# First chunk of x in three transfers, all x transfers contiguous in memory, and the first xBC block's split ahead of the first squares

## Chip, cores and metric

The kernel runs on all 8 cores of one Trainium2 chip. Each core works on its own eighth of the prompt and one of the eight sample requests. The metric is the device time of the slowest core in microseconds, as the median of several runs.

## What is computed

One step of a hybrid decoder layer. The part that matters here is its beginning:

```python
h = rmsnorm(x, w['norm1_g'])            # x * rsqrt(mean(x*x)) * g
proj = h @ w['w_in']                     # one combined projection, columns split among the mixers
a_uv, pool_in, qkv, f_raw, z, xbc, dt_raw, gate_raw = jnp.split(proj, split_points, axis=-1)
```

After it come four mixers (spatial gating, pooling, forgetting attention, a Mamba-2 scan), gated branches, the output projection, and a gated feed-forward block with a final RMSNorm.

## The kernel before

Tokens are columns and channels are partitions: x is held as 8 blocks of 128 channels. Every core projects all 1032 token columns (the 1024 that it may see, and its sample's tokens at both ends) onto keys, values and the xBC channels, in three **chunks** of 344 columns (`CHW`). Everything behind that is done on about 134 to 150 own columns.

The first projections are computed with split operands: a weight block W is cut on ScalarE into a rounded upper part (`w_hi`, `split_hi`, line 1024) and on VectorE into the rest (`w_lo`, `split_lo`, line 1322); x times the gain is cut in the same way, per 128-channel block k, into `h_hi` (`h_upper`, ScalarE, line 1033) and `h_lo` (`h_lower`, VectorE, line 1330). TensorE then makes three matmuls for each of the 8 blocks k (lines 563 to 565), 24 matmuls for one weight block and one chunk. The root mean square is not applied before the projection but to its result: ScalarE squares a chunk (`square`, line 1041, written into the space of `V`), GpSimd adds the 8 blocks up in three steps (`tree`, lines 1772, 1774, 1775), TensorE sums over partitions with a matrix of ones (line 589), ScalarE takes the root (line 1049) and VectorE the reciprocal (line 1336). Only then can an xBC result be scaled out of its PSUM buffer (line 1354); key results are copied out without it (line 1363).

The order on each engine is the order in which the program is written; engines meet only through semaphores. At the start:

- SyncE's queue issues: weight block k0, the vectors `pv`, chunk 0 of x in two halves, weight blocks k1, xbc0, xbc1, then chunks 1 and 2 of x in halves, then constants and further weights. A load of chunk 2 waits until chunk 0's `h_lo` and squares are done, because they share a buffer. All these loads go through one queue.
- TensorE first runs 28 warm-up matmuls on ones, then, chunk by chunk, the four blocks k0, k1, xbc0, xbc1. For chunk 0 it waits before each block for that block's `w_lo`, and before each k for `h_lo`. The sum of squares of chunk 0 stands behind xbc1 of chunk 0. Results go round three PSUM buffers (`ps_pj`), so a block starts only when the block three places before it has been copied out.
- VectorE: `w_lo` of k0, the eight `h_lo` of chunk 0, `w_lo` of k1, xbc0 and xbc1, then the copies of the two key results of chunk 0, the eight `h_lo` of chunk 1, the reciprocal for chunk 0, and the scaled copies of xbc0 and xbc1.

The host prepares x as one array `xT` of the form [128 partitions, 3 chunks, 8 blocks, 344 columns], so that one half of a chunk is, for each partition, a run of 4 x 344 x 4 = 5,504 bytes, and the next partition's run begins 3 x 8 x 344 x 4 = 33,024 bytes further on. A weight block of the stream is one piece of 512 KB, 4,096 bytes for each partition, without gaps.

Of the kernel before, what the change touches and what calls it, by code (L numbers as in the profile page):

```python
# [32 lines left out]
P = 128  # L33
D = 1024
KD = D // P
SEQ, NQ = 1024, 4
# [36 lines left out]
NCH = 3  # L73
CHW = FW // NCH
# [44 lines left out]
AHEAD = 5  # L119

HALF = KD // 2
FIRST = [("k", 0), ("k", 1), ("xbc", 0), ("xbc", 1)]

WARM_UP = 28
# [65 lines left out]
def proj_jobs():  # L190

    jobs = [g + (c,) for c in range(NCH) for g in FIRST]
    for g in GROUPS:
        if g in FIRST:
            pass
# [19 lines left out]
def decoder_layer(nc, a, o):  # L215
    top = ExitStack()

    def sb(scope, name, shape, dt=F32):
        return scope.enter_context(nc.sbuf_tensor(name, shape, dt))
# [3 lines left out]
    def sem(name):  # L223
        if name not in sems:
            sems[name] = top.enter_context(nc.semaphore(name))
        return sems[name]
# [96 lines left out]
    x_in = [sb(r2a, f"x_in{n}", [P, KD, CHW]) for n in range(2)]  # L323
# [100 lines left out]
    def raw_of(g):  # L424

        if GROUPS[g][0] == "v":
            return w_raw[:, 0:3, :, :].rearrange("p s k n -> p (s k n)")[:, 0:KD * VW].rearrange("p (k n) -> p k n", n=VW)
        return w_raw[:, RAW[g], :, :]
# [9 lines left out]
    def weights_split(eng, g):  # L438
        eng.wait_ge(sem("lo_ready"), SPLIT[GROUPS[g]] + 1)
# [23 lines left out]
    @block.sync  # L463
    def _(sp):
        def load_w(g):
            for before in RAW_BEFORE[g]:
                if GROUPS[before] in SPLIT:
                    weights_split(sp, before)
                else:
                    weights_used(sp, before)  # L470
            src = a["w_v"] if GROUPS[g] == ("v",) else a["wstream"][g - (g > GI["v",])]
            sp.dma_start(raw_of(g), src).then_inc(sem(f"ld_w{RAW[g]}"), 16)

        def load_x(c, part):

            if c >= 2 and part == 0:
                sp.wait_ge(sem("h_ready"), KD * (c - 1))
                sp.wait_ge(sem("sq_done"), c - 1)
            k = slice(part * HALF, (part + 1) * HALF)
            sp.dma_start(x_in[c % 2][:, k, :], a["xT"][:, c, k, :]).then_inc(sem(f"ld_x{c}_{part}"), 16)  # L480

        n_stored = [0]

        def store(dst, src):
            sp.dma_start(dst, src).then_inc(sem("stored"), 16)
            n_stored[0] += 1

        load_w(0)
        sp.dma_start(pv[:, :], a["pv"]).then_inc(sem("ld_pv"), 16)
        load_x(0, 0)  # L490
        load_x(0, 1)
        load_w(1)
        load_w(2)
        load_w(3)
        load_x(1, 0)
        load_x(1, 1)
        load_x(2, 0)
        load_x(2, 1)
        sp.dma_start(cst[:, :], a["cst"]).then_inc(sem("ld_cst"), 16)
        sp.wait_ge(sem("zeroed"), 3)  # L500
        sp.dma_start(c_ext[:, :, EP:EP + CV], a["x_hist"][:, 4:6, :]).then_inc(sem("ld_hist"), 16)
        sp.dma_start(p_ext[:, :, EP + 1:EP + 1 + PH], a["p_hist"]).then_inc(sem("ld_hist"), 16)
        sp.dma_start(x_hist[:, :, :], a["x_hist"]).then_inc(sem("ld_xh"), 16)
        sp.dma_start(wsT[:, :, :], a["wsT"]).then_inc(sem("ld_mix"), 16)
        sp.dma_start(cmb[:, :, :], a["cmb"]).then_inc(sem("ld_mix"), 16)
        sp.dma_start(pw[:, :, :], a["pw"]).then_inc(sem("ld_mix"), 16)
        sp.dma_start(f_hist[:, :, :], a["f_hist"]).then_inc(sem("ld_mix"), 16)

        for g in range(NG):
            for n in range(4 if g == 0 else g + AHEAD, min(g + AHEAD + 1, NG)):  # L510
                load_w(n)
            kind = GROUPS[g]
            if kind == ("z", 0):

                prj_filled(sp, ("va", 1))
                sp.dma_start(sel_in[:, :], a["sel"]).then_inc(sem("ld_sel"), 16)
            if g == GATE0:
                sp.dma_start(h0T[:, :, :], a["h0T"]).then_inc(sem("ld_h0"), 16)
                sp.dma_start(smask[:, :], a["smask"]).then_inc(sem("ld_mask"), 16)
            if g == GATE0 + 8:  # L520
                sp.wait_ge(sem("k_scaled"), 4)
                store(o["k"][:, :, 0:P], kT[:, :, SEQ - P:SEQ])
                store(o["k"][:, :, P:P + NQ], kT[:, :, KEYS - NQ:KEYS])
                prj_drained(sp, ("v", NSLOT - 1))
                prj_drained(sp, ("v", NSLOT))
                store(o["v"][0:P, :], V[:, NSLOT - 1, :])
                store(o["v"][P:P + NQ, :], V[0:NQ, NSLOT + NPG, :])
                sp.wait_ge(sem("fdt_done"), 1)
                store(o["logf"][0:P, :], fd[2][:, NSLOT - 1, 0:NH])
                store(o["logf"][P:P + NQ, :], fd[2][0:NQ, NSLOT, 0:NH])  # L530
                sp.wait_ge(sem("va_done"), 2)
                store(o["chunk_v"], va[:, :, VAW - NQ:VAW])
                for b in range(2):
                    prj_drained(sp, ("pool", b))
                store(o["pool"][:, :, 0, :], p_ext[:, :, EP - PH:EP])
                store(o["pool"][:, :, 1, :], p_ext[:, :, PW - PH:PW])
                sp.wait_ge(sem("x_stated"), 6)
                store(o["ssd_conv"], x_state[:, :, :, :])
            if g == RESIDUAL_AT:

                sp.wait_ge(sem("ssd_y"), 2)
                sp.wait_ge(sem("ssd_st"), NSLOT)
                aux_filled(sp, ("hs",))
                sp.dma_start(x1[:, :, :], a["x_own"][:, :, BEFORE:]).then_inc(sem("ld_res"), 16)
            if g == STATE_AT:
                sp.wait_ge(sem("st_prompt"), NH)
                sp.wait_ge(sem("st_sample"), NH - 1)
                aux_drained(sp, ("hs",))
                store(o["ssd"], st_out[:, :, :, :])
        sp.wait_ge(sem("f_stated"), 2)  # L550
        store(o["ffn_conv"], f_state[:, :, :, :])
        sp.wait_ge(sem("y_out"), 1)
        store(o["y"][:, 0:Y_DVE, :], h2[:, 0:Y_DVE, :])
        sp.wait_ge(sem("stored_last"), 16)
        sp.wait_ge(sem("stored"), 16 * n_stored[0])
# [3 lines left out]
    def _(pe):  # L559
# [42 lines left out]
        def first_blocks():  # L602

            for c in range(NCH):
                for kind in FIRST:
                    if c == 0:
# [347 lines left out]
        for g, kind in enumerate(GROUPS):  # L954
            if kind not in SPLIT:
                weights_loaded(pe, g)
            elif kind not in FIRST:
                weights_split(pe, g)
            if kind == FIRST[0]:
                first_blocks()  # L960
            elif kind in FIRST:
                pass
# [43 lines left out]
    def _(act_e):  # L1006
# [12 lines left out]
        def split_hi(kind):  # L1019
            g = GI[kind]  # L1020
            weights_loaded(act_e, g)
            if kind in PART_AFTER:
                weights_used(act_e, GI[PART_AFTER[kind]])
            sig(sc.activation(part_of(w_hi, g), raw_of(g), ACT.Copy), "hi_ready")  # L1024

        def h_upper(c):

            x = x_chunk(c)[0]
            lo, hi = CHUNKS[c]
            for k in range(KD):  # L1030
                if k % HALF == 0:
                    act_e.wait_ge(sem(f"ld_x{c}_{k // HALF}"), 16)
                sig(sc.activation(h_hi[:, k, lo:hi], x[:, k, :], ACT.Copy, scale=vec("g1", k)), "h_hi_done")

        def square(c):
            x = x_chunk(c)[0]
            for part in range(2):
                act_e.wait_ge(sem(f"ld_x{c}_{part}"), 16)
            if c >= 1:
                act_e.wait_ge(sem("sq_halved"), c)  # L1040
            sig(sc.activation(sq[:, :, 0:x.shape[2]], x, ACT.Square), "sq_done")
# [193 lines left out]
        act_e.wait_ge(sem("ld_pv"), 16)  # L1235
        h_upper(0)
        split_hi(("k", 1))
        square(0)
        split_hi(("xbc", 0))
        split_hi(("xbc", 1))  # L1240
        h_upper(1)
        square(1)
# [509 lines left out]
    def _(gp):  # L1752
# [24 lines left out]
        def own_small():  # L1777

            gp.wait_ge(sem("r_done"), NCH)
            for part in range(2):  # L1780
                gp.wait_ge(sem(f"ld_x{NCH - 1}_{part}"), 16)
            gain = pv[:, PV["g1"]:PV["g1"] + KD].unsqueeze(2)
            for at, of in OWN_PARTS[0:2]:
                shape = [P, KD, at.stop - at.start]
                r = r_row[:, L0 + of.start:L0 + of.stop].unsqueeze(1).to_broadcast(shape)
                run(g_.tensor_tensor(h_own[:, :, at], X_LAST[:, :, of], r, ALU.mult))
                sig(g_.tensor_tensor(h_own[:, :, at], h_own[:, :, at], gain.to_broadcast(shape), ALU.mult), "h_small")
# [365 lines left out]
```

## Time and profile before

| | |
|---|---|
| median of 3 runs | 404.68 us (404.34 to 404.76) |
| the profiled execution | 405.32 us |
| its slowest core, first to last instruction | 403.5 us (core 0); the others 401.2 to 402.8 us |
| busy in that span | TensorE matmul 388.2 us (96%), VectorE 177.7, ScalarE 145.1, GpSimd 77.8 |
| mean granted TensorE clock | 0.989 to 0.996 over the eight cores |

The profiled execution's own time is 1.8 us above the span of its slowest core, and 0.64 us above the median of the three runs. In the profile "span" is counted on one core, "idle before" is the time in which an engine did nothing ahead of an instruction and what ended it, and "PEclk" is the granted TensorE clock as a share of 2.4 GHz.

### The profile page before, as it was taken

Reading aid. Unit: us, or ns where it says so; the run is one execution under the profiler, and the core shown is the slowest. Engines: PE = TensorE matmul, PEld = TensorE weight load, DVE = VectorE, ACT = ScalarE, POOL = GpSimd, SP = SyncE. Lnnn points to the kernel's source line nnn. Section 1 sums busy time; section 2 is a strip of 40 time slices with the busy share of each in tenths; the row PEclk is TensorE's granted clock in tenths of the full one; section 3 lists DMA queues with packets and bytes.
Section 4 is the critical chain, followed back from the end, with each engine's and each line's share of the span. In section 5 each row is a group of like instructions: output and inputs, shape, how many; then the busy total and the mean of one; then the engine's idle time right before and its main releaser. Section 6 shows DMA issues by size and latency. Waiting matters only on the chain.

```text
span 403.5 us, 7727 instructions; the slowest of 8 cores (401.2 to 403.5 us)
## 1 busy us (share of the span) xinstructions
PE 388.2 (96%) x3135; PEld 373.8 (93%) x3135; DVE 177.7 (44%) x409; ACT 145.1 (36%) x310; POOL 77.8 (19%) x132
## 2 busy tenths in 40 slices
PE   8789999999999899998999999999999999999993
PEld 8689999999998899987698989999999999999993
DVE  1695647783024672324742302323566666630002
ACT  2864214432278513331542216035333333331110
POOL 1165431486002370010000003610000000000001
PEclk9999999999999999999999999999999999999998
DMA  7997011071029665668564548888889999988961
GB/s 217 291 270 241 1 54 52 3 209 54 0 58 278 195 208 153 185 64 262 186 210 152 162 156 253 275 264 293 273 284 283 294 284 294 290 290 284 282 189 54
DMA packets 25578, 79.15 MB, mean 196 GB/s; under 512 B 4836, under 2 KB 7016, under 8 KB 25416
## 3 DMA queue, kind: packets, MB, share of 16 engines
q1 hardware_dynamic: 25112, 77.93, 63.0%
q0 software_dynamic: 288, 0.53, 0.5%
q8 instruction: 25, 0.41, 0.4%
q10 hardware_dynamic: 144, 0.21, 0.1%
q14 instruction: 9, 0.07, 0.1%
HBM read 77.43 MB, written 1.23 MB: 195 GB/s over the span
## 4 chain that ended last, share of the span: by engine, by line
PE 87%; ACT 5%; DMA 3%; DVE 2%; issue 1%; POOLq 0%; SPq 0%; POOL 0%; ACTq 0%
PE ps_pj L581 37%; PE ps_pj L989 10%; PE ps_pj L563 8%; PE ps_pj L565 7%; PE ps_pj L564 7%; PE ps_aux L569 5%; PE ps_pj L923 3%; PE ps_pj L914 3%; DMA x_in<-in_xT 3%; PE ps_y L569 2%; PE ps_aux L744 1%; PE ps_st L569 1%; PE ps_aux L833 1%; DVE w_lo L1322 1%; ACT w_hi L1024 1%
## 5 line engine op out<-in xcount | busy, mean ns | idle before, releaser
L581 PE MATMUL ps_pj<-h_own,w_raw 128*128 128x134 f32 (+1 forms) x672 | 84.3, 280 | 3.4 <-ACT zs L1091 1.4
L581 PEld LDWEIGHTS ps_pj<-h_own,w_raw 128*128 128x128 f32 x672 | 80.0, 189 | 6.1 <-issue 5.9
L581 PE MATMUL ps_pj<-h,w_raw 128*128 128x134 f32 x704 | 81.0, 277 | 0.0
L581 PEld LDWEIGHTS ps_pj<-h,w_raw 128*128 128x128 f32 x704 | 80.8, 189 | 0.0
L563 PE MATMUL ps_pj<-h_hi,w_hi 128*128 128x344 f32 (+1 forms) x160 | 52.0, 325 | 3.9 <-DVE w_lo L1322 2.2
L565 PE MATMUL ps_pj<-h_hi,w_lo 128*128 128x344 f32 (+1 forms) x160 | 50.5, 315 | 0.0
L564 PE MATMUL ps_pj<-h_lo,w_hi 128*128 128x344 f32 (+1 forms) x160 | 50.4, 315 | 0.0
L989 PE MATMUL ps_pj<-acts,w_raw 128*128 128x134 f32 x352 | 40.7, 277 | 0.0
L989 PEld LDWEIGHTS ps_pj<-acts,w_raw 128*128 128x128 f32 x352 | 40.5, 189 | 0.0
L1220 ACT ACTIVATE cvt<-up,pv 128x134 f32<-128x134 f32 x44 | 21.9, 498 | 51.4 <-DVE up L1659 51.4
L563 PEld LDWEIGHTS ps_pj<-h_hi,w_hi 128*128 128x128 f32 x160 | 30.1, 188 | 5.5 <-DVE w_lo L1322 2.8
L564 PEld LDWEIGHTS ps_pj<-h_lo,w_hi 128*128 128x128 f32 x160 | 30.1, 188 | 0.3
L565 PEld LDWEIGHTS ps_pj<-h_hi,w_lo 128*128 128x128 f32 x160 | 30.1, 188 | 0.0
L1662 DVE SCALAR_TENSOR_TENSOR cvt<-up,pv,cvt 128x134 f32<-128x134 f32 x44 | 15.8, 358 | 24.9 <-ACT cvt L1220 24.9
L1091 ACT ACTIVATE gates<-ps_pj 128x134 f32<-128x134 f32 x32 | 9.0, 280 | 48.3 <-PE ps_pj L581 48.3
L1322 DVE TENSOR_TENSOR w_lo<-w_raw,w_hi 128x1024 fp32r<-128x1024 f32 (+1 forms) x9 | 17.9, 1993 | 10.5 <-ACT w_hi L1024 10.5
L563 PE MATMUL ps_pj<-w_hi,h_hi 128*128 128x264 f32 x72 | 20.6, 285 | 0.0
L564 PE MATMUL ps_pj<-w_lo,h_hi 128*128 128x264 f32 x72 | 20.4, 283 | 0.0
L1905 POOL TENSOR_TENSOR prod<-prod 128x268 f32<-128x268 f32 x8 | 6.0, 755 | 73.8 <-DVE prod L1637 73.7
L565 PE MATMUL ps_pj<-w_hi,h_lo 128*128 128x264 f32 x72 | 20.3, 281 | 0.0
L1674 DVE TENSOR_TENSOR x<-ps_pj,x 128x134 f32<-128x134 f32 x8 | 2.4, 298 | 36.6 <-PE ps_pj L989 36.6
L1663 DVE SCALAR_TENSOR_TENSOR cvt<-up,pv,cvt 128x134 f32<-128x134 f32 x44 | 15.8, 358 | 1.6
(273 smaller groups left out, 547.9 us busy)
## 6 DMA issues: line engine op xcount, KB each, us to landing
w_raw<-in_wstream SPq DMA_DIRECT2D x132, 512.0 KB, 5.5
x_in<-in_xT SPq DMA_DIRECT2D x6, 688.0 KB, 9.6
w_raw<-in_w_v SPq DMA_DIRECT2D x1, 1056.0 KB, 11.2
cst<-in_cst SPq DMA_DIRECT2D x1, 540.0 KB, 9.8
x<-in_x_own SPq DMA_DIRECT2D x1, 536.0 KB, 6.1
out_y<-h SPq DMA_DIRECT2D x1, 335.0 KB
sel_in<-in_sel SPq DMA_DIRECT2D x1, 294.8 KB
wsT<-in_wsT SPq DMA_DIRECT2D x1, 256.0 KB, 5.5
```

The lines of the kernel that those rows point to most:

```text
L563: mm(dst, s_hi, m_hi, start=start, stop=False)
L564: mm(dst, s_hi, m_lo, start=False, stop=False)
L565: return mm(dst, s_lo, m_hi, start=False, stop=stop)
L569: return mm(dst, lhsT, rhs, start=start, stop=stop, skip_group_check=True)
L581: last = mm(dst, raw_of(g)[:, k, :], x[:, k, :], start=k == 0, stop=k == KD - 1)
L914: last = mm(prj(job)[:, i * O:(i + 1) * O], raw_of(g)[:, t, :], yT[:, t, :], start=k == 0, stop=k == 1)
L923: last = mm(prj(job)[:, 0:O], raw_of(g)[:, k, :], mg[:, k, :], start=k == 0, stop=k == KD - 1)
L989: last = mm(prj(("dn", m))[:, 0:O], raw_of(g)[:, t, :], acts[:, e, :], start=e == 0, stop=e == NFF - 1)
L1220: sig(sc.activation(cvt[e % 2][:, s, :], up[:, blk, 0:O], ACT.Identity, scale=vec("fw", blk), bias=vec("fb", blk)), "f_tap0")
L1322: sig(v.tensor_tensor(part_of(w_lo, g), raw_of(g), part_of(w_hi, g).bitcast(F32), ALU.subtract), "lo_ready")
L1662: run(v.scalar_tensor_tensor(x, up[:, blk, 1:1 + O], vec("fw", 2 * NFF + blk), x, ALU.mult, ALU.add))
L1663: sig(v.scalar_tensor_tensor(x, up[:, blk, 2:2 + O], vec("fw", 4 * NFF + blk), x, ALU.mult, ALU.add), "f_conv")
```

## The change

Three things. Chunk 0 of x is loaded in three transfers (blocks 0 to 1, 2 to 3, 4 to 7) in place of two. Each of the seven transfers of x now reads an array of its own (`x0` to `x6`), contiguous in memory, in place of a slice of `xT`. And ScalarE splits the weight block xbc0 ahead of the squares of chunk 0, not behind them.

```diff
+X_PARTS = [(0, 0, 2), (0, 2, 4), (0, 4, 8)] + [(c, p * HALF, (p + 1) * HALF) for c in range(1, NCH) for p in range(2)]
...
-        def load_x(c, part):
+        def load_x(n):
+            c, k0, k1 = X_PARTS[n]
-            if c >= 2 and part == 0:
+            if c >= 2 and k0 == 0:
                 sp.wait_ge(sem("h_ready"), KD * (c - 1))
                 sp.wait_ge(sem("sq_done"), c - 1)
-            k = slice(part * HALF, (part + 1) * HALF)
-            sp.dma_start(x_in[c % 2][:, k, :], a["xT"][:, c, k, :]).then_inc(sem(f"ld_x{c}_{part}"), 16)
+            sp.dma_start(x_in[c % 2][:, k0:k1, :], a[f"x{n}"]).then_inc(sem(f"ld_x{n}"), 16)
...
             for k in range(KD):
-                if k % HALF == 0:
-                    act_e.wait_ge(sem(f"ld_x{c}_{k // HALF}"), 16)
+                for n, (chunk, k0, _) in enumerate(X_PARTS):
+                    if (chunk, k0) == (c, k):
+                        act_e.wait_ge(sem(f"ld_x{n}"), 16)
...
         split_hi(("k", 1))
+        split_hi(("xbc", 0))
         square(0)
-        split_hi(("xbc", 0))
         split_hi(("xbc", 1))
...
-            "xT": np.ascontiguousarray(channels(np.concatenate([xs, xp[end - SEQ:end], xs]).T)
-                                       .reshape(P, KD, NCH, CHW).transpose(0, 2, 1, 3)),
+            **{f"x{n}": np.ascontiguousarray(xT[:, k0:k1, c0 * CHW:(c0 + 1) * CHW]) for n, (c0, k0, k1) in enumerate(X_PARTS)},
```

How the change moves instructions. ScalarE at the program's start; `w_hi` is a weight block's upper part, `h_hi` that of x, `V` holds the squares, `r_row` is the root. Before:

```order
L1024 ACTIVATE w_hi<-w_raw 128x1024
L1033 ACTIVATE h_hi<-x_in,pv 128x344 x8
L1024 ACTIVATE w_hi<-w_raw 128x1024
L1041 ACTIVATE V<-x_in 128x2752
L1024 ACTIVATE w_hi<-w_raw 128x1024 x2
L1033 ACTIVATE h_hi<-x_in,pv 128x344 x8
L1041 ACTIVATE V<-x_in 128x2752
L1049 ACTIVATE r_row<-ps_aux,eps 128x344
```

ScalarE at the same place now:

```order
L1023 ACTIVATE w_hi<-w_raw 128x1024
L1033 ACTIVATE h_hi<-x_in,pv 128x344 x8
L1023 ACTIVATE w_hi<-w_raw 128x1024 x2
L1042 ACTIVATE V<-x_in 128x2752
L1023 ACTIVATE w_hi<-w_raw 128x1024
L1033 ACTIVATE h_hi<-x_in,pv 128x344 x8
L1042 ACTIVATE V<-x_in 128x2752
L1050 ACTIVATE r_row<-ps_aux,eps 128x344
```

One `w_hi`, that of xbc0, has gone from behind the first squares to ahead of them; the third and fourth `w_hi` are no longer neighbours.

SyncE's DMA queue at the program's start; `in_wstream` are the weights, `pv` the vectors, `in_xT` is x. Before:

```order
L472 DMA w_raw<-in_wstream 128x1024
L489 DMA pv<-in_pv 128x250
L480 DMA x_in<-in_xT 128x1376 x2
L472 DMA w_raw<-in_wstream 128x1024 x3
L480 DMA x_in<-in_xT 128x1376 x4
```

The same place now:

```order
L473 DMA w_raw<-in_wstream 128x1024
L490 DMA pv<-in_pv 128x250
L481 DMA x_in<-in_x 128x688 x2
L481 DMA x_in<-in_x 128x1376
L473 DMA w_raw<-in_wstream 128x1024 x3
L481 DMA x_in<-in_x 128x1376 x4
```

Chunk 0 takes three issues, of 344, 344 and 688 KB, and everything behind it is issued one place later. TensorE, VectorE and GpSimd keep their orders.

## Rows read from the trace of the kernel before

**Rows 1.** The page's first line: the span of the slowest core.

```profile
span 403.5 us, 7727 instructions; the slowest of 8 cores (401.2 to 403.5 us)
```

**Rows 2.** TensorE's waits on core 0: us in total, times, longest.

```profile
PE ps_pj L563 <- DVE w_lo L1322: 2.2, 2, 1.4
PE ps_pj L563 <- DVE h_lo L1330: 1.7, 2, 1.0
```

**Rows 3.** The chain that ended last, core 0: start us, us, what.

```profile
2.12 10.80 DMA x_in<-in_xT
...
12.95 1.82 ACT h_hi L1033 x4
...
14.85 1.04 ACT w_hi L1024
15.89 2.39 ACT V L1041
...
19.26 3.37 DVE w_lo L1322
```

**Rows 4.** Timeline of TensorE, core 0: start us, us, what [idle before <-releaser].

```profile
17.20 0.42 PE L563 MATMUL ps_pj<-h_hi,w_hi 128*128 128x344 f32 x1 [0.81 <-DVE w_lo L1322]
...
20.93 0.32 PE L565 MATMUL ps_pj<-h_hi,w_lo 128*128 128x344 f32 x1
22.67 0.42 PE L563 MATMUL ps_pj<-h_hi,w_hi 128*128 128x344 f32 x1 [1.42 <-DVE w_lo L1322]
...
34.72 0.42 PE L563 MATMUL ps_pj<-h_hi,w_hi 128*128 128x344 f32 x1
```

**Rows 5.** Timeline of VectorE, core 0.

```profile
15.93 1.22 DVE L1322 TENSOR_TENSOR w_lo<-w_raw,w_hi 128x1024 fp32r<-128x1024 f32 x1 [0.33 <-ACT w_hi L1024]
...
26.14 3.97 DVE L1330 SCALAR_TENSOR_TENSOR h_lo<-x_in,pv,h_hi 128x344 fp32r<-128x344 f32 x8
31.68 2.30 DVE L1336 RECIPROCAL r_row<-r_row 128x344 f32<-128x344 f32 x1 [1.57 <-ACT r_row L1049]
```

**Rows 6.** Timeline of GpSimd, core 0.

```profile
18.36 3.17 POOL L1772 TENSOR_TENSOR sq_half<-V 128x1376 f32<-128x1376 f32 x1 [16.42 <-ACT V L1041]
21.61 2.54 POOL L1774 TENSOR_TENSOR sq_half<-sq_half 128x688 f32<-128x688 f32 x1
24.23 1.79 POOL L1775 TENSOR_TENSOR sq_half<-sq_half 128x344 f32<-128x344 f32 x1
```

**Rows 7.** Timelines of VectorE and GpSimd around 170 us, core 0.

```profile
169.69 1.18 DVE L1524 TENSOR_TENSOR CT_far<-CT_far,CT 128x260 f32<-128x260 f32 x2
...
169.91 0.67 POOL L1876 TENSOR_TENSOR xw<-xdt,eD 128x256 f32<-128x256 f32 x1 [19.88 <-DVE xdt L1515]
```

**Rows 8.** The first sum of squares on TensorE, core 0 and then core 1.

```profile
30.32 0.74 PE L589 MATMUL ps_aux<-sq_half,ones 128*128 128x344 f32 x2
...
29.90 0.74 PE L589 MATMUL ps_aux<-sq_half,ones 128*128 128x344 f32 x2
```

**Rows 9.** All cores: span and mean granted clock.

```profile
core 1: 402.1 us, clock 0.989
```

**Rows 10.** Stretches of core 0: busy us (instructions) of PE, PEld, DVE, ACT, POOL; PEclk; DMA share; GB/s.

```profile
5.00:9.00 4.00, 4.00 (x29) 4.00 (x29) 1.23 (x1) 0.54 (x1) 0.00 (x0) 1.00 0.94 237
13.00:17.00 4.00, 2.39 (x14) 1.83 (x12) 3.11 (x5) 4.00 (x6) 0.00 (x0) 1.00 1.02 320
```

**Rows 11.** The DMA issue under way at 3.2 us, core 0: size, us to landing.

```profile
w_raw<-in_wstream SPq DMA_DIRECT2D x1, 512.0 KB, 13.1
```

**Rows 12.** Core 1: its first real matmuls, and a stretch's clock (columns as in rows 10).

```profile
12.02 0.62 PE L563 MATMUL ps_pj<-h_hi,w_hi 128*128 128x344 f32 x1 [2.91 <-DVE h_lo L1330]
...
14.00:16.00 2.00, 2.00 (x9) 2.00 (x8) 1.78 (x4) 2.00 (x4) 0.00 (x0) 0.50 0.95 297
```

**Rows 13.** Core 2: its first real matmul, and a stretch's clock.

```profile
11.88 0.40 PE L563 MATMUL ps_pj<-h_hi,w_hi 128*128 128x344 f32 x1 [1.85 <-DVE h_lo L1330]
...
14.00:16.00 2.00, 2.00 (x9) 2.00 (x9) 1.76 (x4) 2.00 (x3) 0.00 (x0) 0.50 1.00 304
```

More of the change, by code:

```diff
@@ L489, in _ @@
         sp.dma_start(pv[:, :], a["pv"]).then_inc(sem("ld_pv"), 16)
-        load_x(0, 0)
-        load_x(0, 1)
+        for n in range(3):
+            load_x(n)
         load_w(1)
@@ L494, in _ @@
         load_w(3)
[L495 to L498, printed above, removed]
+        for n in range(3, len(X_PARTS)):
+            load_x(n)
         sp.dma_start(cst[:, :], a["cst"]).then_inc(sem("ld_cst"), 16)
@@ L1036, in square @@
             x = x_chunk(c)[0]
-            for part in range(2):
-                act_e.wait_ge(sem(f"ld_x{c}_{part}"), 16)
+            for n, (chunk, _, _) in enumerate(X_PARTS):
+                if chunk == c:
+                    act_e.wait_ge(sem(f"ld_x{n}"), 16)
             if c >= 1:
@@ L1779, in own_small @@
             gp.wait_ge(sem("r_done"), NCH)
-            for part in range(2):
-                gp.wait_ge(sem(f"ld_x{NCH - 1}_{part}"), 16)
+            for n in range(len(X_PARTS) - 2, len(X_PARTS)):
+                gp.wait_ge(sem(f"ld_x{n}"), 16)
             gain = pv[:, PV["g1"]:PV["g1"] + KD].unsqueeze(2)
@@ L2103 @@
         state = x["state_ssd"][0, c]
+        xT = channels(np.concatenate([xs, xp[end - SEQ:end], xs]).T)
         maps.append({
             "wstream": wstream, "pv": pv, "w_v": w_v, "wsT": wsT, "cmb": cmb, "pw": pw, **caches,
-            "xT": np.ascontiguousarray(channels(np.concatenate([xs, xp[end - SEQ:end], xs]).T)
-                                       .reshape(P, KD, NCH, CHW).transpose(0, 2, 1, 3)),
+            **{f"x{n}": np.ascontiguousarray(xT[:, k0:k1, c0 * CHW:(c0 + 1) * CHW]) for n, (c0, k0, k1) in enumerate(X_PARTS)},
             "x_own": channels(np.concatenate([xp[end - PR - BEFORE:end - PR], xs, xp[end - PR:end]]).T),
```

## The prediction

> **What bounds the kernel now.** I read the page first. The slowest core's span is 403.5 us [rows 1]. Then the waits of TensorE: behind the start there are only a few, and of those at the start the largest is for `w_lo`, 2.2 us in two waits, the longest 1.4 [rows 2]. Then the chain that ended last, in its first 31 us [rows 3]. The reader is to see there that the end of the kernel hangs on the arrival of x: the second half of chunk 0 lands 10.80 us after its issue, at 12.92; ScalarE makes four `h_hi` (12.95), `w_hi` of k1 (14.85), then the squares (15.89, 2.39 us) and only then, from 18.28, `w_hi` of xbc0; VectorE's `w_lo` of xbc0 starts at 19.26 and takes 3.37 us up to the first matmul of xbc0 at 22.67. The timeline of TensorE shows the same from the other side [rows 4]: k1 starts at 17.20, its last matmul at 20.93; at the pace inside a block (24 matmuls from 17.20 to 21.09, 0.16 each) xbc0 could start at 21.09. So 22.67 - 21.09 = 1.58 us of TensorE are lost in this place.
>
> Why `w_lo` takes 3.37 us there and 1.22 for k1 [rows 5]: GpSimd adds up the squares from 18.36 to 21.53 [rows 6], and `w_lo`, which reads two SBUF operands, ends 1.1 us behind that. The three sums then take 3.17, 2.54 and 1.79 us though each has half the elements of the one before: each of the last two stands behind a `w_lo` in its turn. The two engines take turns by whole instructions here.
>
> Does a saving at the start reach the end? The first sum of squares is on TensorE at 30.32 on core 0 and 29.90 on core 1 [rows 8], and the spans end at 403.5 and 402.1 [rows 1, 9]: 373.2 and 372.2 us later. The rest is nearly a constant, so I carry a saving through one to one.
>
> **Part 1, the split moved.** ScalarE now does `w_hi` of xbc0 at the end of `w_hi` of k1, 15.89, if the weights are there. They are the third block behind x: an issue under way at 3.2 us, begun about 3.1, lands 13.1 later, at 16.2 [rows 11]. So `w_hi` 16.2 to 17.2, `w_lo` of xbc0 17.2 to 18.4 at the free price of 1.22, since GpSimd has no squares yet. TensorE finds it ready at 21.09: gain 1.58.
>
> What is late next, behind the moved split: the squares, 17.2 to 19.6 (before 15.89 to 18.28, so 1.3 later); `w_hi` of xbc1 to 20.5; GpSimd's first sum 19.6 to 22.8. `w_lo` of xbc1 stands behind it and ends 1.1 later, at 23.9, where TensorE wants it at 21.09 + 3.8 = 24.9: hidden by 1 us. The key copies of chunk 0 behind it (about 1 us before `h_lo` of chunk 1 in the old order, the buffer of k0 after half of it) free xbc1's buffer at 24.5: hidden by 0.4. Then `h_lo` of chunk 1, eight in 3.97 us [rows 5], which before began when GpSimd was nearly done. Now GpSimd's second sum (behind `w_lo`, 23.9 to 25.5) holds them up from 24.9 to 25.5, and the third (0.8 of its 1.79 us are work, the rest waiting) gets in between. I take 25.5 + 3.97 + 0.8 = 30.3 for their end. VectorE's reciprocal of chunk 0 started at 31.68, with VectorE idle 1.57 us before it; with TensorE 1.58 earlier it would start at 30.1, so it is 0.2 late. The matmul at 34.72 [rows 4], whose PSUM buffer waits for that reciprocal and the scaled copy, has no slack: its 0.42 us is the length of one that had waited. So 0.25 goes back. The load of chunk 2 of x waits for the squares, and so goes out 1.3 later, at about 19.6, the constants and the next weights behind it too. Its first use on ScalarE is behind the root of chunk 0, just ahead of the reciprocal (31.68, now 30.1), 10 us after the issue, where queued transfers here take 10.8 [rows 3] with 2 MB ahead of them and this one has less. Even late it is used by TensorE only behind the whole of chunk 1, over 10 us on. Nothing.
>
> Sum of part 1: 1.58 - 0.25 = 1.3 us.
>
> **Part 2, three transfers.** One more issue on SyncE's queue, 0.4 to 0.5 us, beside a queue whose transfers wait 10 us for bandwidth: nothing. The first quarter lands earlier, but TensorE is bound by the last part, whose bytes come at the same place in the queue. In itself it gives 0 on core 0. It does shorten TensorE's gap behind the warm-up, which matters for the clock (below).
>
> The Trainium skill ("DMA: Bandwidth & Descriptors", Rules for kernel authors) speaks against it: at least 1 MiB for each DMA, with about 2 us fixed for one. If that were paid in series, part 2 would cost 2 us and the sum would turn to a loss of 0.7. The trace has two transfers of 512 KB landing between 12.92 [rows 3] and 16.2 [rows 11], that is 1.05 MB in 3.3 us or 320 GB/s, the rate of the engines themselves [rows 10]: queued transfers pay no such gap one after the other, and I count none.
>
> **Part 3, contiguous x.** In 5 to 9 us, where x is moved, 16 engines are 0.94 busy and move 237 GB/s, that is 252 at full share; in 13 to 17, where weights are moved, 320 at 1.02, that is 314 [rows 10]. Chunk 0 is 1.41 MB: 5.6 us at 252, 4.5 at 314. Nothing in the trace tells whether the gaps of 33,024 bytes between rows cause this or the row's length, or the start of all eight cores at once. Bounds: 0 (not the layout) and 1.1 us (all of it), all on the chain's first piece. I take 0.5, the middle.
>
> The page cited above (Latency and other measured facts) has a loss of rate only for row pitches that are large powers of two, 512 KiB and up, at a few MiB above all. By that rule 33,024 bytes cost nothing and part 3 gives 0; the sum is then part 1 alone.
>
> **The sum.** Core 0: 1.3 + 0.5 = 1.8 us, from 403.5 to 401.7. Core 1, at 402.1 before, must not stay behind it: see the clock. On the profiled execution's own time: 405.32 - 1.8 = 403.5. The median of the runs shown is 0.64 below that execution, so 402.9 for the median. I forecast **402.9 us**.
>
> **Rivals.**
> *The layout gives nothing* (the rule above): 1.3 us, 403.4.
>
> *All of the layout, and the other cores too:* 1.3 + 1.1 = 2.4, 402.3.
>
> *The wait moves to the sum of squares.* If GpSimd's third sum can't get in between eight `h_lo` that follow each other without a gap, it runs behind them: 25.5 + 3.97 + 0.8 = 30.3, and TensorE, which wants it at 30.32 - 1.58 = 28.7, waits 1.6 us. Part 1 is then worth 0, the total 0 to 1.1, 403.6 to 404.7. Against it: at 169.69 two such VectorE instructions queued back to back take 1.18 us with a GpSimd one of 0.67 in them, begun at 169.91 [rows 7], so GpSimd got in behind the first. One case only.
>
> *The clock.* On core 1 TensorE idled 2.91 us between warm-up and x, and ran at 0.50, half clock (1.2 GHz), in 14 to 16 us [rows 12]; on core 2 it idled 1.85 and ran at 0.50 there too [rows 13]; on core 0, with two waits for `h_lo` of 1.7 together [rows 2], it stayed at 1.00 [rows 10]. Before, that cost little: core 1 still reached its first sum at 29.90. Now the slack is gone. With the first quarter of x early, the gap moves: from a warm-up that ends at about 10.0 (core 2: 11.88 - 1.85) four blocks of 0.47 are done by 12, and block 4 waits for the last part, on core 0 until 12.95 plus one `h_hi` and one `h_lo` of about 0.6, 14.2, if nothing lands earlier: one gap of 2.2, more than core 2's. At half clock a matmul costs 0.29 against 0.16 us. If core 0 falls at 14.2 and stays for 6.7 us (about core 1's stretch), the rest of k0 (12 matmuls) ends at 17.6, k1 at 22.9, against 22.67: 0.2 slower at that place, so 404.9 with no help of the layout. **This is the one that can end slower:** at k1's end later than 22.67 + 0.8 it is slower by more than 0.2%, which takes some 8 us of half clock. That gives 405.5. For it: three transfers make the gap one piece. Against: no core shows 8 us, and a faster x closes the gap. A milder form, a core falling for a few us, gives 403.5 to 404.5.
>
> **How the numbers follow.** Within 0.2%, 0.8 us, is about what a measurement can't tell from no change. Chances: the forecast (1.5 to 2.1 gained) 0.35; layout nothing 0.17; all of the layout 0.18; the wait moves to the sum 0.10 (half of it faster by over 0.8); mild clock fall 0.13 (half faster); clock fall to slower 0.05; that the split isn't what TensorE waited for 0.02. Faster: 0.35 + 0.17 + 0.18 + 0.05 + 0.06 = 0.81; slower 0.05; within 0.14. Range: 401.6 to 404.4. The low end is the whole layout's 402.3 less 0.7, since a landing waits for the slowest of 16 engines and may gain more than their mean; the high end takes in the mild clock fall and most of the case of the sum, and leaves out some 0.15 above.
>
> **What the profile after would show.** Part 1 right: no `w_lo` wait ahead of xbc0, its `w_lo` at 1.2 us, squares 1 to 1.5 us later, `w_lo` of xbc1 still about 3.4. The return of 0.25: VectorE with no idle time before the first reciprocal. Part 3 right: 300 GB/s or more in 5 to 9 us and the last part of chunk 0 landing at 12 or earlier on core 0; wrong: 12.9. The rival of the sum: a TensorE wait at line 589 on GpSimd. The clock: PEclk below 1.00 on core 0 behind 12 us. I am wrong if the first sum on TensorE is at 28.5 or earlier and the span isn't shorter by the same.

## The result, and the profile after

| | median | range | runs |
|---|---|---|---|
| before | 404.72 us | 404.23 to 406.77 | 13 |
| after | 407.14 us | 405.60 to 408.18 | 13 |

The ratio after to before is 1.0047, 95% interval 1.0031 to 1.0062: slower by half a per cent. The prediction was 402.9, faster. Medians here and in experiments 1 to 8 are those of all executions; ranges, ratios, counts and the table of experiment 9 leave out those in which the cores of a whole die were disturbed (one of the 13 after: without it the median is 406.81).

The page's first line and the cores of the profiled execution (406.38 us), beside [rows 1]:

```profile
span 404.6 us, 7728 instructions; the slowest of 8 cores (399.4 to 404.6 us)
```

```profile
core 0: 400.9 us, clock 0.990
core 1: 404.6 us, clock 0.991
core 2: 399.8 us, clock 0.994
...
core 5: 404.1 us, clock 0.992
...
core 7: 404.0 us, clock 0.991
```

Before, the eight cores lay between 401.2 and 403.5. Now five lie between 399.4 and 400.9, sooner than any core before, and three lie above 404. It was so in every run: over the 12 counted here, 45 of 96 core spans are above 402.7 us, 2 to 6 in each run, with a mean of 404.4; the mean of the other 51 is 400.0. So the change does gain about 2 us on one half of the cores and loses about 2 on the other half, and the metric is the slowest of eight.

**The first 28 us went nearly as predicted.** VectorE on core 1, which answers to [rows 5]:

```profile
16.88 1.23 DVE L1323 TENSOR_TENSOR w_lo<-w_raw,w_hi 128x1024 fp32r<-128x1024 f32 x1 [0.63 <-ACT w_hi L1023]
20.22 3.35 DVE L1323 TENSOR_TENSOR w_lo<-w_raw,w_hi 128x1024 fp32r<-128x1024 f32 x1 [2.11 <-ACT w_hi L1023]
...
24.47 8.02 DVE L1331 SCALAR_TENSOR_TENSOR h_lo<-x_in,pv,h_hi 128x344 fp32r<-128x344 f32 x8
32.41 2.29 DVE L1337 RECIPROCAL r_row<-r_row 128x344 f32<-128x344 f32 x1
```

`w_lo` of xbc0 takes 1.23 us in place of 3.37, that of xbc1 3.35, and the wait of 1.42 us ahead of xbc0 is gone. The first sum of squares is on TensorE at 28.01 on this core and 27.86 on core 2 (before: 29.90 and 29.79):

```profile
28.01 0.74 PE L588 MATMUL ps_aux<-sq_half,ones 128*128 128x344 f32 x2
```

```profile
27.86 0.74 PE L588 MATMUL ps_aux<-sq_half,ones 128*128 128x344 f32 x2
```

One step came out otherwise: the prediction had the PSUM buffer for xbc1 free 0.4 us before TensorE wants it. On core 1 TensorE is there first. The last matmul of xbc0 starts at 23.77; xbc1 starts at 24.16, 0.1 us behind the end (24.06) of VectorE's copy of k0, which frees the buffer:

```profile
23.57 0.49 DVE L1364 COPY kT<-ps_pj 128x340 f32<-128x340 f32 x1
```

```profile
23.77 0.32 PE L564 MATMUL ps_pj<-h_hi,w_lo 128*128 128x344 f32 x1
24.16 0.39 PE L562 MATMUL ps_pj<-h_hi,w_hi 128*128 128x344 f32 x1
```

**Then comes the new thing:** the eight `h_lo` of chunk 1 take 8.02 us on core 1, against 3.97 before. On core 2, whose span is 399.8, they take 5.11, as GpSimd's third sum of chunk 0 now lies among them:

```profile
24.06 5.11 DVE L1331 SCALAR_TENSOR_TENSOR h_lo<-x_in,pv,h_hi 128x344 fp32r<-128x344 f32 x8
29.22 2.30 DVE L1337 RECIPROCAL r_row<-r_row 128x344 f32<-128x344 f32 x1
```

A single `h_lo` holds all the difference. The instructions of this line by duration (min/median/max in ns), core 1 and then core 2:

```profile
L1331 DVE SCALAR_TENSOR_TENSOR h_lo<-x_in,pv,h_hi x24: 565/571/3479, 8.8 to 44.9; 128x344 fp32r<-128x344 f32 x24
```

```profile
L1331 DVE SCALAR_TENSOR_TENSOR h_lo<-x_in,pv,h_hi x24: 564/568/1242, 8.8 to 40.2; 128x344 fp32r<-128x344 f32 x24
```

What stands beside it is on GpSimd. Core 1:

```profile
25.18 1.09 POOL L1776 TENSOR_TENSOR sq_half<-sq_half 128x344 f32<-128x344 f32 x1
...
28.91 3.20 POOL L1773 TENSOR_TENSOR sq_half<-V 128x1376 f32<-128x1376 f32 x1 [1.95 <-PE ps_aux L588]
```

Core 2:

```profile
28.77 3.44 POOL L1773 TENSOR_TENSOR sq_half<-V 128x1376 f32<-128x1376 f32 x1 [2.22 <-PE ps_aux L588]
```

GpSimd's first sum of chunk 1 writes into the buffer that TensorE's first sum reads, so it starts 0.9 us behind that one's start. On core 1 the last of the eight `h_lo` would have run from about 28.98 (24.47 + 5.11 - 0.6) to 29.6; GpSimd began at 28.91 and kept it out until its 3.20 us were over. On core 2 the last `h_lo` started at about 28.6, GpSimd at 28.77, and it was GpSimd that lost: 3.44 us, the 0.27 of the tail of the `h_lo` in them. Before, GpSimd's sum began on core 0 at 31.23, 1.7 us behind the start of the last `h_lo` (26.14 + 3.97 - 0.57 = 29.54), and could not meet it:

```profile
31.23 3.16 POOL L1772 TENSOR_TENSOR sq_half<-V 128x1376 f32<-128x1376 f32 x1 [4.51 <-PE ps_aux L589]
```

The Trainium skill ("SBUF — State Buffer", Who interferes with whom) has VectorE and GpSimd share one pair of SBUF ports under an exclusive lock. The trace agrees: 3479 ns for an instruction of 568.

**What TensorE pays** on core 1, and the clock behind it (columns as in rows 10):

```profile
32.54 0.42 PE L562 MATMUL ps_pj<-h_hi,w_hi 128*128 128x344 f32 x1 [0.49 <-DVE h_lo L1331]
35.44 0.42 PE L562 MATMUL ps_pj<-h_hi,w_hi 128*128 128x344 f32 x1 [2.16 <-DVE ext L1355]
```

```profile
36.00:38.00 2.00, 2.00 (x9) 2.00 (x8) 0.29 (x1) 0.00 (x0) 0.00 (x0) 0.50 0.88 255
38.00:40.00 2.00, 2.00 (x11) 2.00 (x10) 0.00 (x0) 0.00 (x0) 0.00 (x0) 0.69 0.48 187
```

Core 2 has neither wait, and its clock stays at full speed:

```profile
36.00:38.00 2.00, 2.00 (x14) 2.00 (x14) 1.66 (x4) 0.00 (x0) 0.00 (x0) 1.00 0.96 389
```

The last `h_lo` is late by 0.49 us for TensorE; then the reciprocal, at 32.41 in place of about 29.6 (24.47 + 5.11), makes the scaled copy late, and k1 of chunk 1 waits 2.16 us for a PSUM buffer. After those two pauses TensorE was granted half its clock (1.2 GHz) for about 3 us: 9 matmuls in 2 us against 14. From its first sum to its end core 1 takes 404.6 - 28.01 = 376.6 us, core 2 371.9.

### The profile page after: what moved, and what is told of

It reads as the page before. It is cut to its first block, busy times and chain, and to the rows that moved or that the text cites. A ratio compares the mean times of both kernels' runs of the same rounds, so it can differ in the third digit from the quotient of the medians.

```text
span 404.6 us, 7728 instructions; the slowest of 8 cores (399.4 to 404.6 us)
## 1 busy us (share of the span) xinstructions
PE 389.3 (96%) x3135; PEld 374.3 (93%) x3135; DVE 180.4 (45%) x409; ACT 145.6 (36%) x310; POOL 77.3 (19%) x132
## 3 DMA queue, kind: packets, MB, share of 16 engines
HBM read 77.43 MB, written 1.23 MB: 194 GB/s over the span
## 4 chain that ended last, share of the span: by engine, by line
PE 84%; DVE 5%; ACT 5%; DMA 3%; issue 1%; SPq 1%; POOLq 0%; POOL 0%; ACTq 0%; DVEq 0%
PE ps_pj L580 37%; PE ps_pj L988 10%; PE ps_pj L562 7%; PE ps_pj L564 7%; PE ps_pj L563 7%; PE ps_aux L568 5%; PE ps_pj L922 3%; DMA w_raw<-in_wstream 3%; PE ps_pj L913 3%; PE ps_y L568 2%; DVE h_lo L1331 2%; PE ps_aux L743 1%; PE ps_st L568 1%; PE ps_aux L832 1%; DVE w_lo L1323 1%
## 5 line engine op out<-in xcount | busy, mean ns | idle before, releaser
L1663 DVE SCALAR_TENSOR_TENSOR cvt<-up,pv,cvt 128x134 f32<-128x134 f32 x44 | 15.8, 358 | 25.0 <-ACT cvt L1221 25.0
L1323 DVE TENSOR_TENSOR w_lo<-w_raw,w_hi 128x1024 fp32r<-128x1024 f32 (+1 forms) x9 | 16.5, 1828 | 10.9 <-ACT w_hi L1023 10.9
L1331 DVE SCALAR_TENSOR_TENSOR h_lo<-x_in,pv,h_hi 128x344 fp32r<-128x344 f32 x24 | 16.2, 738 | 4.0 <-ACT h_hi L1033 4.0
```

The lines of the kernel that those rows point to most:

```text
L1323: sig(v.tensor_tensor(part_of(w_lo, g), raw_of(g), part_of(w_hi, g).bitcast(F32), ALU.subtract), "lo_ready")
L1331: sig(v.scalar_tensor_tensor(h_lo[:, k, lo:hi], x[:, k, :], vec("g1", k), h_hi[:, k, lo:hi].bitcast(F32), ALU.mult, ALU.subtract), "h_ready")
L1663: run(v.scalar_tensor_tensor(x, up[:, blk, 1:1 + O], vec("fw", 2 * NFF + blk), x, ALU.mult, ALU.add))
```

## The experiments

The theory: one lost turn on one instruction, in 2.65 us of waits and then a clock fall, turns a gain of 2 us into a loss. The main rival: something else in the new start (the layout, the third transfer, the clock at 14 us) splits the cores. Experiments 1 to 4 ran on one chip (before: 404.67, median of 32); 5, 6, `contig_two` and the first `wait_busy` on a second; `three_only` and the three repeats of 9 to 11 on a third.

**1. `split_only`: before, with the one moved line.**

```diff
+        split_hi(("xbc", 0))
         square(0)
-        split_hi(("xbc", 0))
```

> The kernel before with one line moved: ScalarE splits xbc0 ahead of the squares of chunk 0; x as before. Theory (a turn lost to GpSimd): TensorE's first sum comes about 1.5 us earlier than before, GpSimd's first sum of chunk 1, released by it, starts near 29.6, and the last of the eight h_lo of chunk 1 starts near 29.4. So on some cores GpSimd comes first, the eight h_lo take 8.0 us in place of 5.1, TensorE waits 2.2 us for the scaled copy and then runs some 3.5 us at half clock; such a core ends near 405, the others near 401. Time 404 to 407, spans in two groups. Rival 1 (the new layout of x slows some cores): no second group, all spans 1.3 us shorter, 403.4. Rival 2 (the clock at the start, before the first sum): no second group either, as the gap behind warm-up is that of before.

Measured: 406.34 us, ratio 1.0035 (1.0014 to 1.0056). The moved split alone is slower. Three of eight cores lose the turn (`h_lo` of chunk 1: 8.02 or 8.03), and end at 402.7, 405.7 and 404.3; the others at 399.8 to 401.3. Core 5 and core 6 have nearly the same two waits (0.45 and 2.16 us, 0.50 and 2.15), but of the two only core 6's clock falls:

```profile
36.00:38.00 2.00, 2.00 (x14) 2.00 (x13) 0.09 (x1) 0.00 (x0) 0.00 (x0) 1.00 0.87 350
```

```profile
36.00:38.00 2.00, 2.00 (x8) 2.00 (x8) 0.40 (x1) 0.00 (x0) 0.00 (x0) 0.50 0.82 293
```

From the first sum to the end core 5 takes 374.9 us, core 6 377.6, the cores with the turn kept 371.9 to 373.3. So the lost turn costs 3 us, the clock fall behind it another 1.6 to 2.7. The turn is lost less often here than in the changed kernel: 18 of 96 core spans are above 402.7, and two of the 12 executions have none.

**2. `x_only`: the new transfers and layout, the split where it was.**

```diff
-        split_hi(("xbc", 0))
         square(0)
+        split_hi(("xbc", 0))
```

> The changed kernel with the split of xbc0 back behind the squares: only the three transfers and the contiguous arrays. Theory of the turn: h_lo of chunk 1 start behind GpSimd's third sum as before and take 4.0 us, GpSimd's next sum starts 1 us behind their end, no core is hit; spans 0.5 to 1.5 us shorter than before by the earlier x, 403.2 to 404.2. Rival 1 (layout): two groups of spans, 405 or more. Rival 2 (clock at the start): some cores at half clock in 13 to 18 us and slower than before by up to 1 us.

Measured: 404.88 us, ratio 1.0002 (0.9984 to 1.0020). `h_lo` of chunk 1 takes 3.97 us on every core, no turn is lost, spans are 400.9 to 402.1. The median core is 0.65 us sooner than before (401.55 against 402.2 over all runs), the slowest of eight only 0.15 (402.99 against 403.14, means). The 403.2 to 404.2 expected for the kernel was missed. Core spans above 402.7 come without a lost turn too: 10 of 88 here, 32 of 248 of before on this chip, with means of 403.55 and 403.25. So the 45 of 96 above are a measure of the lost turns, not their exact count.

**3. `after_wait`: the changed kernel, GpSimd held until `h` of chunk 1 is complete.**

```diff
+            if c == 1:
+                gp.wait_ge(sem("h_ready"), KD * (c + 1))
```

> The changed kernel with one wait more on GpSimd: its sums of chunk 1 start only when the eight h_lo of chunk 1 are done. Theory of the turn: no core is hit, h_lo of chunk 1 take 5.1 us on all, one group of spans, 398.5 to 401, time 401.5 to 402.8. Rival 1 (layout) and rival 2 (clock at the start): two groups as in the changed kernel, 406 to 407.5.

Measured: 403.49 us, ratio 0.9972 (0.9955 to 0.9989), against 1.0047 for the same kernel without the one wait more. The 401.5 to 402.8 expected was missed by 0.7 us. Spans are 399.4 to 400.7; of 64 core spans one is above 402.7. GpSimd on core 1 now starts behind `h_lo`, and the reciprocal follows the root without a loss:

```profile
29.19 3.17 POOL L1775 TENSOR_TENSOR sq_half<-V 128x1376 f32<-128x1376 f32 x1 [2.77 <-DVE h_lo L1331]
```

```profile
29.45 2.30 DVE L1337 RECIPROCAL r_row<-r_row 128x344 f32<-128x344 f32 x1 [0.41 <-ACT r_row L1050]
```

**4. `after_fill`: the changed kernel, TensorE kept busy through the wait.**

```diff
+FILL = 7
...
+                    if c == 1 and kind == ("k", 1):
+                        for _ in range(FILL):
+                            part(ps_y[:, 0:P], ones[:, :], ones[:, :])
```

> The changed kernel with 7 matmuls of 128 by 128 on ones (two passes each, 0.17 us a pass, 2.3 us together) on TensorE ahead of block k1 of chunk 1, the place where it waits for the scaled copy on a core that lost its turn. It adds work that is thrown away. Theory: on a core that is hit they lie inside the wait of 2.2 us and keep TensorE busy, so the clock stays at 1.00 and the core gains the half-clock stretch, 1.7 us; on a core that isn't hit they cost 2.3 us less nothing. Both groups come together near 402 to 403, time 404 to 405. If the half clock is no cost of its own, the hit cores stay at 404 to 405.5 and the time at 406.5 or more.

Measured: 405.02 us, ratio 1.0000 (0.9987 to 1.0014). In the profiled execution four cores lose the turn here and none of them falls in clock; they end at 402.3 to 403.6, 374.9 to 375.6 us behind their first sum. The wait for the copy is down to

```profile
34.84 0.42 PE L563 MATMUL ps_pj<-h_hi,w_hi 128*128 128x344 f32 x1 [0.60 <-DVE ext L1359]
```

because the throw-away matmuls lie in it. So about 1.3 us of the loss was the clock's, the rest the lost turn's. The four other cores pay about 1.7 us for matmuls that they didn't need (373.6 behind the first sum against 371.9).

**5. `after_halves`: GpSimd's first sum of chunk 1 as two instructions.**

```diff
+            if c == 1:
+                run(g_.tensor_tensor(t[:, 0:2, 0:w], sq[:, 0:2, 0:w], sq[:, 4:6, 0:w], ALU.add))
+                sig(g_.tensor_tensor(t[:, 2:4, 0:w], sq[:, 2:4, 0:w], sq[:, 6:8, 0:w], ALU.add), "sq_halved")
+            else:
                 sig(g_.tensor_tensor(t[:, :, 0:w], sq[:, 0:4, 0:w], sq[:, 4:8, 0:w], ALU.add), "sq_halved")
```

> The changed kernel, except that GpSimd's first sum of chunk 1 (3.2 us, one instruction) is issued as two instructions on half of it each, about 1.6 us each. Theory (VectorE's last instruction of h_lo of chunk 1 loses its turn to one whole GpSimd instruction): on the cores where GpSimd starts first, the loss is that of one half. The eight instructions of h_lo span about 5.1 + 1.6 = 6.7 us and not 8.02, TensorE's wait for the copy of ext falls from 2.16 to 0.6 us or less, its granted clock stays at 1.00 between 36 and 40 us, and such a core ends at about 401.0 to 402.0 and not at 402.7 to 405.7. Median of the slowest core 403 to 404.5. Rival (it is not the length of the turn: VectorE waits until GpSimd is through with both sums, or the loss comes from elsewhere): h_lo 8 us or more, wait and clock fall as in the changed kernel, 406 to 407.

Measured: ratio 0.9975 (0.9952 to 0.9997). The microseconds, 421.95 against 422.87 of before, are those of a chip that grants less clock late in the kernel (last section), so only the ratio can be held against the expectation. Five cores lose the turn, and their `h_lo` lose 1.4 us with it and not 2.9. Core 0:

```profile
23.94 6.53 DVE L1331 SCALAR_TENSOR_TENSOR h_lo<-x_in,pv,h_hi 128x344 fp32r<-128x344 f32 x8
```

```profile
28.38 1.71 POOL L1774 TENSOR_TENSOR sq_half<-V 128x688 f32<-128x688 f32 x1 [1.95 <-PE ps_aux L588]
30.18 1.83 POOL L1775 TENSOR_TENSOR sq_half<-V 128x688 f32<-128x688 f32 x1
```

VectorE gets its turn between the two halves. So the price is the length of the one GpSimd instruction that came first. The wait for the copy is 1.42 to 1.44 us and not the 0.6 or less that I expected: 2.65 us of waits less the 1.49 that the turn is shorter by are 1.2, so 0.6 could not be expected. The clock stays at 1.00 where the wait is so short, as expected.

**6. `split_wait`: before, with the moved split and the GpSimd wait, x as before.** Its edit is that of 1 and 3 together.

> The kernel before with only the first xBC block's split moved ahead of the squares, and with GpSimd's first sum of chunk 1 made to wait until h of chunk 1 is complete; x lies and is loaded as before. Theory: this is the gain of the moved split without the turn that it costs. h_lo of chunk 1 takes 4 to 5.1 us on every core, no wait for the copy of ext, spans of 400.0 to 401.2, median 403 to 404. Against the changed kernel with the same wait (403.49) it says what the new transfers and layout of x add: 0 to 0.5 us. Rival (the gain of that kernel came from the layout of x and not from the split): median 404.3 to 404.9, as before.

Measured: ratio 0.9965 (0.9948 to 0.9981), `h_lo` of chunk 1 5.1 us on every core, no wait for the copy. The expected microseconds don't hold on this chip; as a ratio it is what was expected, and not to be told from the 0.9972 of the kernel with the new x. The moved split carries most of the gain: the median core is 1.45 us sooner than before (418.2 against 419.65), 2.0 in `after_wait` (400.2 against 402.2).

**7. `contig_two` and 8. `three_only`: the layout alone, the third transfer alone.**

```diff
-X_PARTS = [(0, 0, 2), (0, 2, 4), (0, 4, 8)] + [(c, p * HALF, (p + 1) * HALF) for c in range(1, NCH) for p in range(2)]
+X_PARTS = [(c, p * HALF, (p + 1) * HALF) for c in range(NCH) for p in range(2)]
...
```

```diff
-            sp.dma_start(x_in[c % 2][:, k0:k1, :], a[f"x{n}"]).then_inc(sem(f"ld_x{n}"), 16)
+            sp.dma_start(x_in[c % 2][:, k0:k1, :], a["xT"][:, c, k0:k1, :]).then_inc(sem(f"ld_x{n}"), 16)
...
```

(both against the changed kernel, and both with the split put back as in 2)

> The kernel before with only the layout of x changed: each half of a chunk contiguous, the first chunk still in two transfers, the split where it was. Theory: the halves come at most some tenths of a microsecond sooner (the changed kernel's x came 0.15 us sooner on core 0, and about 1 us sooner on cores 1 and 5), h_lo of chunk 1 keeps its 3.97 us, no turn is lost: 404.0 to 404.9, no difference from before that can be told. Rival 1 (layout is worth the whole of the earlier arrival): 403.3 to 403.9. Rival 2 (an earlier first sum brings GpSimd into h_lo of chunk 1 here too): some cores at 402.7 to 405 and a median above 405.

> The kernel before with only the first chunk's x in three transfers (two quarters and a half), layout and split as before. Theory: nothing, since x lands as a whole when its last part does: ratio 0.9985 to 1.0015, first sum of squares at 29 to 30.3 us, h_lo of chunk 1 at 3.97 us. Rival: the first quarter's early landing moves the squares and so the sum ahead by 0.3 us or more, 404.0 or less.

Measured: 0.9991 (0.9961 to 1.0021) and 1.0006 (0.9989 to 1.0022). Neither can be told from no change; the median core of `contig_two` is 0.55 us sooner than before on its chip, that of `three_only` 0.2 later. The rate in 5 to 9 us does move with the layout, and not with the number of transfers. Core 0 of `contig_two`:

```profile
5.00:9.00 4.00, 4.00 (x31) 4.00 (x31) 1.23 (x1) 1.06 (x1) 0.00 (x0) 1.00 0.92 256
```

As a mean of the eight cores, strided x comes at 235 GB/s before and 234 in `three_only`, contiguous x at 256 in `contig_two` and 255 in `x_only`; in the changed kernel itself it is 248, and 244 in its repeat. For 1.41 MB that is 6.0 us against 5.5 to 5.8. The last part of chunk 0 lands, as a mean of the cores, at 12.33 before, 12.68 in `three_only`, 11.70 in `contig_two` and 12.05 in `x_only`. So the layout brings it some 0.6 us sooner, and the third transfer, by which the last part is issued 0.47 later (2.60 against 2.12), seems to take half of that back. These are single executions, so the two sizes are not shown beyond doubt: `contig_two` and the first two stand beside other kernels with the same loads at 12.35 and 12.55 (`split_only`, `split_wait`) and 11.6 to 12.2 (contiguous, three transfers).

**9. The changed kernel again, 10. the same with the wait again, 11. and `wait_busy` twice: on one chip.** `wait_busy` adds to the GpSimd wait four throw-away matmuls in block k0 of chunk 0 (not of chunk 1, as its expectation says):

```diff
+KEEP_BUSY = {2: 1, 4: 3}
...
+                if job == FIRST[0] + (0,) and k in KEEP_BUSY:
+                    for _ in range(KEEP_BUSY[k]):
+                        part(ps_y[:, 0:P], ones[:, :], ones[:, :])
```

> The changed kernel with the same GpSimd wait, and with throw-away 128x128 matmuls on TensorE in the first block of chunk 1: one ahead of k = 2 and three ahead of k = 4, where the kernel with the wait shows pauses of 0.8 to 1.5 us. Theory A (what is left of spread between cores, 401.6 to 403.3 against 399.4 to 400.7, is a clock fall at such a pause): no core above 401.3, median 402 to 403. Theory B (the pauses of that length cost only themselves): same as with the wait alone, 403.3 to 403.7, or up to 0.3 more for the added matmuls.

> The changed kernel once more, on the chip that runs the next three, so that they can be compared directly. On a chip whose clock stays at 1.00 to the end: 406 to 407.5, ratio to before 1.003 to 1.006; on one whose clock is lowered late, the same ratio or a little nearer to 1, since the slowest core there is partly set by the late clock.

> The changed kernel with GpSimd's first sum of chunk 1 held until h of chunk 1 is complete, once more. Theory: ratio to before 0.996 to 0.998, ratio to the changed kernel on the same chip 0.990 to 0.995. Rival (the gain was that chip's alone): no difference from the changed kernel.

> The same with the throw-away matmuls, once more. If the pauses ahead of k = 2 and k = 4 are worth what the last runs showed (a ratio to before of 0.9947), it stays 0.5 to 1.2 us below the kernel with the wait alone; the rival is that the two are equal, 0.996 to 0.998 both.

`wait_busy` on the second chip: ratio 0.9947 (0.9926 to 0.9968). On the third chip (before: 404.49, median of 14):

| | median (executions) | ratio to before | core spans above 402.7 |
|---|---|---|---|
| the changed kernel | 406.66 us (8) | 1.0038 (1.0017 to 1.0059) | 25 of 64 |
| with the GpSimd wait | 402.35 us (4) | 0.9939 (0.9917 to 0.9961) | 0 of 32 |
| and throw-away matmuls | 402.47 us (8) | 0.9951 (0.9932 to 0.9970) | 0 of 64 |

The result repeats on another chip, and so does its cure: 4.3 us between the changed kernel and the same one with a wait. That is a little more than the 0.5 to 1.0% expected between the two, and 0.9939 is below the 0.996 to 0.998 expected against before. The throw-away matmuls add nothing that shows; theory A of `wait_busy` is not borne out. The version with the wait beats both kernels.

**What decides the turn.** In the profiled executions of the changed kernel (twice), `split_only`, `after_fill` and `after_halves` there are 40 cores. In 20 of them GpSimd's sum starts 4.44 to 4.49 us behind the first `h_lo` of chunk 1, and all 20 lose the turn; in 20 it starts 4.54 to 5.46 behind it, and none does. A difference of 0.05 us decides over 3 to 4.6 us (less with the halves).

Why so many cores lie just at the edge: GpSimd starts 0.91 us behind TensorE's first sum, and where TensorE had to wait for VectorE's copy of k0, both engines go on from the same moment, the end of this copy. The eight `h_lo` start 0.41 us behind it (24.47 - 24.06 on core 1) and the first sum 3.95 (28.01 - 24.06), always 3.54 to 3.55 apart. That is too close. 14 of the 20 losing cores pause ahead of xbc1 in this way, and the other six have 3.54 to 3.58 as well. The cores that keep the turn have 3.63 or more; all but one of them (3.71, at a lowered clock) come to the buffer when it is already free. Before, it was 4.18 on core 0 (30.32 - 26.14). So it is the cores on which TensorE gained most that lose; why it gains more on some than on others in each execution, no run settles.

## Why the prediction was wrong

**Part 1, the gain of 1.58: right.** The wait ahead of xbc0 is gone, `w_lo` fell from 3.37 to 1.2, and the cores that keep the turn have their first sum and their end about 2 us sooner. One to one through the rest is right too: 371.8 to 372.5 us from the first sum to the end on the cores of the changed kernel that keep the turn, 372.2 and 373.2 before.

**Part 1, "what is late next": the step that failed.** The prediction followed the moved squares to `w_lo` of xbc1, the key copies, `h_lo` and the reciprocal, and priced what goes back at 0.25 us. It did not ask what TensorE's earlier sum releases. GpSimd's first sum of chunk 1 hangs on it, and the prediction's own numbers collide: the first sum at 30.32 - 1.58 = 28.74, GpSimd 0.91 later (31.23 - 30.32) at 29.65; the end of `h_lo` at 30.3, so its last instruction at 29.73. By these, all of part 1, the two start within 0.1 us of each other. The price was to be had as well: 3.16 us for the sum, 0.57 for the `h_lo`. Measured, `h_lo` ends at 29.17 (core 2) or 32.49 (core 1), and in place of 0.25 us nothing goes back, or 2.65 us of waits, 3.0 at the end of the kernel and with the clock 4.6 in all. The prediction's own sign of being wrong stands on core 1: the first sum at 28.01, earlier than 28.5, and a span that is longer. The buffer for xbc1, "hidden by 0.4", was missed too, and where TensorE caught up with it GpSimd always came too near.

**The 1.58 was counted as if all cores shared it.** About one core in two loses the turn (8 of 16 in the two profiled executions of the changed kernel). With eight cores and the slowest as the metric, even a chance of one in ten for each, if they were independent, would meet 57% of executions (1 - 0.9^8).

**Part 2, three transfers, nothing: borne out as far as it can be told.** `three_only` shows 1.0006, with an interval of 0.7 us to either side; the landing may be some 0.3 us later.

**Part 3, 0.5 us for the layout: about right in size, not in effect.** The rate rises from 235 to between 244 and 256 GB/s, worth 0.2 to 0.5 us, and the median cores of `x_only` and `contig_two` gain 0.65 and 0.55; the slowest of eight gains too little to tell. The test that I had named for core 0 (300 GB/s, or x at 12 us) fails: 237 GB/s, and 12.8. The layout is at most a quarter of the distance to the 320 of the weights [rows 10].

**The rivals.** That the layout gives nothing is how the time came out, but not the rate: contiguous x came at 244 to 256 GB/s against 235. The sum of squares starved by `h_lo` did not come: GpSimd's third sum took 1.09 us between them. The clock fell at the start on core 0 (0.54 in 14 to 16 us) and its x landed late, at 12.79. Its first sum came at 28.90, about 1 us behind those of cores 1 and 2, and it ended at 400.9 against the 399.4 to 399.8 of the others that kept the turn; GpSimd was late with it (5.46 us), so it kept its turn. The case that ended slower had the right ingredients, TensorE's idle time and half a clock, in another place. The chance of slower, 0.05, stood only on the start.

## What to carry to other kernels

When a step is made earlier, follow not only who waited for it but what it releases on the other engines, and lay the start of each released instruction beside those that it shares SBUF access with: here a 3.2 us GpSimd instruction that starts 0.05 us too soon costs VectorE a whole turn. A release that is sometimes too early is mended by a wait on purpose, or by cutting the long instruction. On eight cores with the slowest as the metric, a race between engines that goes wrong on one core in two goes wrong in every execution (12 of 12 here), so look at the cores one by one before the median.

## What the runs showed of the hardware

- The clock's answer to the same pauses isn't always the same. Of 11 cores that waited 0.45 to 0.50 and then 2.16 us (the changed kernel twice, `split_only`) 8 fell to half clock (0.50 to 0.55 in 36 to 38 us), 3 did not (374.9 to 375.2 us from the first sum to the end, against 376.3 to 377.6). With one wait of 1.42 to 1.44 us none of 5 fell; with throw-away matmuls in the second wait, which left 0.60 of it, none of 4. What tells the 3 from the 8 is open.
- The second chip lowers TensorE's clock from about 250 us on, in all four kernels profiled there. Core 0 of the kernel before on the first and of `wait_busy` on the second, in the same stretch:

```profile
300.00:350.00 50.00, 50.00 (x439) 50.00 (x438) 30.63 (x97) 16.83 (x42) 0.00 (x0) 1.00 0.93 291
```

```profile
300.00:350.00 50.00, 50.00 (x385) 50.00 (x384) 27.63 (x84) 14.43 (x36) 0.00 (x0) 0.86 0.81 252
```

  385 matmuls in place of 439, and 422.87 us in place of 404.7 for the kernel before. Up to 20 us all its cores are at 1.00; between 20 and 50 us cores 6 and 7, in `wait_busy` cores 4 and 5 too, are for a while lower, down to 0.81 in a stretch of 2 us, the other cores are not. The five cores of `after_halves` that lost the turn (0, 2, 3, 4, 5) stayed at 1.00 there.
